# Both mixers, prompt units: projection slices moved from before the second step to behind it

### What is the reference?

```python
def _diff_block(q, qpos, k, v, kpos, lam):
    s = jnp.einsum('bqhcd,bkhcd->bchqk', q, k).astype(jnp.float32) * (HEAD_DIM ** -0.5)
    vis = (kpos[None, :] // CHUNK) <= (qpos[:, None] // CHUNK)
    p = jax.nn.softmax(jnp.where(vis, s, -jnp.inf), axis=-1)
    w = p[:, 0] - lam * p[:, 1]
    return jnp.einsum('bhqk,bkhe->bqhe', w.astype(v.dtype), v)

def _sb_block(q, qpos, k, v, kpos):
    z = jnp.einsum('bqhd,bkhd->bhqk', q, k).astype(jnp.float32) * (HEAD_DIM ** -0.5)
    vis = kpos[None, :] < qpos[:, None]
    log_keep = jnp.where(vis, jax.nn.log_sigmoid(-z), 0.0)
    later = lax.cumsum(log_keep, axis=3, reverse=True) - log_keep
    w = jnp.where(vis, jnp.exp(jax.nn.log_sigmoid(z) + later), 0.0)
    return jnp.einsum('bhqk,bkhd->bqhd', w.astype(v.dtype), v)

def _fox_block(q, dq, qpos, k, v, dk, kpos):
    s = jnp.einsum('bqhd,bkhd->bhqk', q, k).astype(jnp.float32) * (HEAD_DIM ** -0.5)
    bias = jnp.moveaxis(dq, 1, 2)[..., :, None] - jnp.moveaxis(dk, 1, 2)[..., None, :]
    vis = kpos[None, :] <= qpos[:, None]
    p = jax.nn.softmax(jnp.where(vis, s + bias, -jnp.inf), axis=-1)
    return jnp.einsum('bhqk,bkhd->bqhd', p.astype(v.dtype), v)

def _trunk(x, c, past, wts):
    for l in range(DEPTH):
        ...
        h = _rmsnorm(x, wts['norm_mix'][l]) * (1.0 + sc1) + sh1
        # proj = h @ w_in is split into q, k, v; the blocks above; then @ w_out
        ...
        x = x + g1 * out
        h = _rmsnorm(x, wts['norm_ffn'][l]) * (1.0 + sc2) + sh2
        x = x + g2 * _moe(h, wts['w_router'], wts['b_router'], wts['w_gate'][l], wts['w_up'][l], wts['w_down'][l])
```

### What was edited?

For the prompt units of both mixers (`t` from 0 to 3), the slices that stood between the scores of unit `u + 1` and the second step of unit `u` (four at `t = 0`, two otherwise) are now issued behind the second step, together with those that already stood there. Six slices in one stretch are then followed by the value products, as before; the last two slices and the sample units (`t = 4`) stay as they were.

```diff
@@ even_pe
                     first(u + 1)
-                    k = 4 if t == 0 else 2
-                    fuse_product(pe, 0, n, 0, k)
                     second(u)
                     if t == 2 and i < N_DIFF:
                         ada_sum(pe, ada_chunk(i, 0), bank[7])
-                    fuse_product(pe, 0, n, k, 6)
+                    fuse_product(pe, 0, n, 0, 6)
                     values(u)
@@ fox_pe
                     scores(u + 1)
-                    k = 4 if t == 0 else 2
-                    fuse_product(pe, 1, n, 0, k)
                     turn(u)
                     if t == 3:
                         ada_sum(pe, i + 16, bank[7])
-                    fuse_product(pe, 1, n, k, 6)
+                    fuse_product(pe, 1, n, 0, 6)
                     values(u)
```

### What does the profiler show before the change?

The page is one execution under the profiler, slowest core; times in us unless marked ns, Lnnn a source line. Parts: engine busy times, 40 slices in busy tenths (PEclk is TensorE's granted clock), DMA queues, the critical chain, the costliest instruction groups (busy, mean ns, idle before and its releaser), DMA issues. The chain is left out here.

```text
span 1777.8 us, 22790 instructions
## 1 busy us (share of the span) xinstructions
PE 1496.0 (84%) x7971; PEld 1170.2 (66%) x7979; DVE 1027.2 (58%) x1341; ACT 863.7 (49%) x1512; POOL 498.2 (28%) x383
## 2 busy tenths in 40 slices
PE   3399999997947999999916999999889399999970
PEld 0387777764736877777715877777567277887760
DVE  0545532225455899899856433343363568889865
ACT  2233334445124877777614333343341268878751
POOL 1200111110104666566421000000001246666531
PEclk8699999998977999999956999999889599999985
DMA  8245553133044999899661333442421379999944
GB/s 282 74 159 188 177 183 102 67 127 102 1 192 155 380 350 347 341 360 347 264 239 50 97 102 102 130 145 97 155 71 63 140 287 374 368 368 370 351 188 173
DMA packets 148608, 358.62 MB, mean 202 GB/s; under 512 B 18660, under 2 KB 80868, under 8 KB 122420
## 3 DMA queue, kind: packets, MB, share of 16 engines
q1 hardware_dynamic: 136184, 333.25, 52.0%
q0 software_dynamic: 12352, 24.40, 3.7%
HBM read 341.87 MB, written 33.56 MB: 211 GB/s over the span
## 5 line engine op out<-in xcount | busy, mean ns | idle before, releaser
L583 PE MATMUL bank<-ring_r,arena_r 128*128 128x512 f32 x816 | 323.9, 397 | 0.0
L582 PE MATMUL bank<-ring_r,hT_r 128*128 128x384 f32 x640 | 238.7, 373 | 4.3 <-DVE ring_r L637 4.3
L584 PE MATMUL bank<-ring_r,work_r 128*128 128x384 f32 x640 | 216.9, 339 | 0.0
L583 PE MATMUL bank<-ring_r,hT_r 128*128 128x384 f32 x640 | 216.7, 339 | 0.0
L1905 DVE TENSOR_TENSOR ring_r<-ring,arena_r 128x1024 fp32r<-128x1024 f32 x102 | 169.5, 1698 | 40.3 <-ACT arena_r L1899 40.2
L1905 DVE TENSOR_TENSOR ring_r<-ring,work_r 128x1024 fp32r<-128x1024 f32 x102 | 175.0, 1741 | 28.6 <-ACT work_r L1899 28.5
L583 PEld LDWEIGHTS bank<-ring_r,arena_r 128*128 128x128 f32 x816 | 157.4, 193 | 31.3
L1905 DVE TENSOR_TENSOR ring_r<-ring,hT_r 128x1024 fp32r<-128x1024 f32 x102 | 145.9, 1458 | 25.0 <-ACT hT_r L1899 23.9
L1899 ACT ACTIVATE hT_r<-ring 128x1024 fp32r<-128x1024 f32 x136 | 136.2, 1054 | 37.7 <-DMA ring<-in_w_gate 37.7
L582 PEld LDWEIGHTS bank<-ring_r,hT_r 128*128 128x128 f32 x640 | 121.3, 190 | 45.5 <-issue 43.5
L1899 ACT ACTIVATE arena_r<-ring 128x1024 fp32r<-128x1024 f32 x136 | 134.6, 1051 | 27.4 <-DMA ring<-in_w_down 27.2
(11 more groups left out here) (357 smaller groups left out, 2980.6 us busy)
## 6 DMA issues: line engine op xcount, KB each, us to landing
ring<-in_w_gate SPq DMA_DIRECT2D x68, 1024.0 KB, 6.9
ring<-in_w_up SPq DMA_DIRECT2D x68, 1024.0 KB, 7.3
ring<-in_w_down SPq DMA_DIRECT2D x68, 1024.0 KB, 7.2
bc<-in_w_ada SPq DMA_DIRECT2D x40, 1024.0 KB, 6.8
bc<-in_w_in_even SPq DMA_DIRECT2D x64, 192.0 KB, 3.9
bc<-in_w_in_odd SPq DMA_DIRECT2D x64, 192.0 KB, 3.5
ring<-in_w_ada SPq DMA_DIRECT2D x4, 2048.0 KB, 11.8
arena<-moe_out SPq DMA_DIRECT2D x8, 1024.0 KB
```

Of the source, the lines that this page charges most:

```text
L582: nc.tensor.matmul(acc, rows_hi, w_hi, start=first, stop=False)
L583: nc.tensor.matmul(acc, rows_hi, w_lo, start=False, stop=False)
L584: return nc.tensor.matmul(acc, rows_lo, w_hi, start=False, stop=last)
```

### How long did it take before?

| what | before |
|---|---|
| time, three runs (us) | 1778.7, 1777.8, 1762.39; median 1777.8 |
| profiled execution: own time, span (us) | 1779.54, 1777.8 |
| granted TensorE clock, mean over the span | 0.913 |
| TensorE matmul busy (us) | 1496.0 (84%) |
| VectorE busy (us) | 1027.2 (58%) |
| ScalarE busy (us) | 863.7 (49%) |
| projection matmuls, L582, L583 and L584, 640 of each (us) | 238.7, 216.7, 216.9 |

### What was predicted before the run?

The prediction took TensorE to bound both mixers. New waits of 18.4 us less about 5 us saved gave net +13 us, from 1777.8 to about 1791 us; it predicted 1790 us, range 1774 to 1802 us.

### Faster or slower?

Run time went up by 0.68%.

| what | before | after |
|---|---|---|
| time (us), median of 15 runs each | 1773.05 (1762.39 to 1783.65) | 1782.06 (1776.54 to 1790.73) |
| ratio to before | | 1.0068, 95% interval 1.0046 to 1.0091 |
| profiled execution: own time, span (us) | 1779.54, 1777.8 | 1782.06, 1780.2 |

By the ratio the kernel is slower by 0.68%, some 12 us (0.0068 x 1773). The ratio is not the quotient of the two medians, which lie 9.0 us apart (1.0051); both values are inside the interval. The two profiled spans differ by only 2.4 us, so the span is not where to look; the mixers are.

A forecast was written before the change was run, and what follows sets the result against it.

The forecast's parts named there:

- TensorE bounds both mixers, and the change removes no work: Both mixers: TensorE busy 239.89 of 240 and 268.29 of 270 us, so any new wait there lengthens the kernel.
- No wait at t = 1 to 3: Units with t from 1 to 3: no wait, though the second step comes two slices earlier, about 1.1 us.
- New wait in the differential units with t = 0: Second step reached at 189.52, weights ready at 191.11: about 1.6 us wait, in four differential blocks 6.4 us.
- New wait in the forgetting units with t = 0: Second step reached at 1118.53, weights ready at 1119.60: about 1.05 us wait, in eight blocks 8.4 us.
- New wait in the stick-breaking units with t = 0: Three stick-breaking blocks that still have slices: estimated wait of 1.2 us each, 3.6 us.
- Five us back: One stretch of slices fewer per prompt unit saves 0.09 us, in 60 units about 5 us.
- The net of +13 us: Whole kernel: 18.4 us of new waits against about 5 us saved, net +13 us, under one per cent slower.
- The time of 1790 us: Whole kernel: predicted 1790 us, range 1774 to 1802 us, counted from 1777.8 us.

### Why was the prediction nearly right?

The main cause: at `t = 0`, in the fourteen blocks that have projection slices, TensorE now stands at the second step until ScalarE and VectorE have made its input, where before it ran four slices (2.1 us). That adds 15.7 us to the mixers. With the four slices at `t = 0` put back and the rest of the change kept the kernel took 0.9996 of the time before; with those four slices moved and nothing else it took 1.0091.

- **TensorE bounds both mixers, and the change removes no work.** Right: it was busy for 239.89 of 240 us in the first mixer, and 12 us of longer mixers came out as a kernel 0.68% slower.
- **No wait at t = 1 to 3.** Right: those units became 0.04 to 0.06 us shorter, or, in stick-breaking, stayed. Their weights are made one unit ahead.
- **New wait in the differential units with t = 0, 1.6 us in each of four blocks, 6.4 us.** Measured 1.51 to 1.58 us each, 6.25 us. Subtracting the place of the first slice from the end of the weights gave the wait, because nothing in that chain became slower or faster: from the start of the unit's own scores to its weights it took 4.07 us before and 4.06 after.
- **New wait in the forgetting units with t = 0, 1.05 us in each of eight blocks, 8.4 us.** Too high: 6.1 us. This step failed in the count and in one block. Projection tiles run six units ahead of the attention, so in the second mixer as in the first the last block has no slices, and seven blocks remain. Six of them lost 0.98 to 0.99 us each. The first lost only 0.19 us, because TensorE had already waited 0.60 us there ahead of the value products, and the six slices now in front of them cover that.
- **New wait in the stick-breaking units with t = 0, an estimate of 1.2 us in each of three blocks, 3.6 us.** Measured 3.35 us.
- **Five us back, since every prompt unit has one stretch of slices fewer and the first matmul of a stretch costs 0.09 us more than the others.** This is the term that was mis-sized most: 1.5 us in the units with `t` = 1 to 3 (what the units with `t` = 0 saved is inside their 15.7 us). The busy time of the first matmuls of the slices (L582) did fall by 5.1 us (238.7 to 233.6), but the units with `t` = 1 to 3 became only 0.04 to 0.06 us shorter, and the stick-breaking ones not at all. The second step directly behind the scores gives part of the 0.09 us back: in a differential unit the transpose starts 0.12 us after the masking matmuls of the scores, where a slice started 0.09 us after them. In stick-breaking it gives all of it back: the running sums start 0.12 us after the scores too, and their first matmul then takes 0.27 us to the next start, where behind slices it took 0.21 (`t` = 1).
- **The net of +13 us.** The two misses, 2.7 us too much waiting and 3.5 us too much saving, nearly cancel, and that is luck: the blocks with slices came out at +14.2 us, and the ratio of 1.0068 amounts to 12 us.
- **The time of 1790 us.** Measured 1782.06 us, 8 us less. The forecast counted from the median of three runs, 1777.8 us; in fifteen runs that median is 1773.05 us, 4.75 us lower.

What makes the wait as long as it is was not in the prediction. Of the 1.46 us that TensorE waits in a differential unit with `t` = 0 behind the first block, 1.16 us come from ScalarE's order: it copies projection rows out of a bank ahead of the unit's exponentials, and that copy can start only when the last two slices of the block before are done. With the exponentials issued first and the slices left where the change puts them, the wait fell to 0.30 us and the kernel took 0.9984 (0.9953 to 1.0015) of the time before. Both sides of this are queues served in order, as the trace shows: in such a unit the maxima that the exponentials need were done at 192.03 us, and the exponentials started at 193.09, behind the copy. The Trainium skill says the same in "PSUM — Partial Sum Buffer", section "Engine vs sequencer instructions": the queues of ScalarE, VectorE and GpSimdE are strictly first in, first out, and matmuls start and complete in program order. The trace agrees on TensorE too: for 1.46 us no slice passes the waiting transpose, though before the change the slices did start at this point.

### What carries over to other kernels?

Independent work in front of a step that waits for another engine is cover: size it by the chain (4.1 us here from the start of a differential unit's own scores to its weights, 190.85 to 194.91, of which two slices and the next unit's scores cover 2.7, to 193.51) unit by unit, since this pipeline has one unit per block whose input is started late. The units whose weights are made one unit ahead gave their cover away for nothing; the unit with `t` = 0 needed two slices in forgetting attention, where two left no wait, and by estimate three in differential attention, where two left 0.36 us and a slice takes 0.52. Before moving cover, look at what the engines at the other end do ahead of the chain: one copy issued later there was worth as much as two slices here.

### What did the runs show of the hardware?

A single pair of profiles can hide an effect of this size: both mixers together grew by 12.3 us and the spans by 2.4 us, because the rest of the kernel varies as much; the stretch between the mixers alone took anything from 565.1 to 576.5 us in six traces of kernels that do not differ there. Within the mixers, where TensorE is full and at its full granted clock, the same unit under the same order of work repeated to within 0.02 us from block to block and from kernel to kernel, apart from the first block and the last one with slices (0.13 us in stick-breaking). So there a table of unit lengths settles what 10 to 15 timed runs give only to about 0.3%.
